# Output weights and output tiles split inside attention, and four waits of the next stages re-placed

### What is the reference?

```
for i in range(2):
    a = rmsnorm(h, mix_norm_g[i])
    mix = nsa(a, w_in, ...) if i == 0 else stick_breaking(a, sb_w_in, sb_w_out)
    h = h + mix                    # both mixers end in  o @ w_out
    a = rmsnorm(h, ffn_norm_g[i])
    h = h + (silu(a @ w1) * (a @ w3)) @ w2
return rmsnorm(h, final_norm_g)
```

### Which lines change?

Six things are done. (1) In the last group of attention, ScalarE and VectorE also split the weights of output strips 0 and 1 and six of the eight tiles of attention's output (0, 1, 2, 4, 5, 6), as extra steps at given units. (2) The last emptying of attention's output banks goes from the attention block to the start of the middle block, where tiles 3 and 7 are split; TensorE takes these two last in each output strip. (3) In the middle block each weight strip is split three strips ahead of its use in place of two. (4) Query pieces 0 and 1 are split during the last feed-forward chunk of the middle block in place of its end. (5) The clearing of `klo` goes to the middle block, and pieces 2 and 3 go between the small clears of the next one. (6) In the first pair of stick-breaking attention, strip(1, 1) is multiplied before the first scores, and turn(0, 1) and turn(0, 2) after strip(2, 0).

```diff
+LAST_STEPS = {
+    "act": {4: ("weights_high", 0), 6: ("weights_high", 1), 8: ("output_high", 0), 9: ("output_high", 1),
+            10: ("output_high", 2), 11: ("output_high", 4), 12: ("output_high", 5), 21: ("output_high", 6)},
+    "dve": {5: ("weights_low", 0), 7: ("weights_low", 1), 9: ("output_low", 0), 10: ("output_low", 1),
+            11: ("output_low", 2), 12: ("output_low", 4), 13: ("output_low", 5), 22: ("output_low", 6)},
+}
...
-            return s if last else None
+            return s if last and s < 3 * GROUPS - 1 else None
...
+            def weights_high(s):
+                act.wait_ge(w_loaded[s], 16)
+                act.wait_ge(scored, LAST_GROUP)
+                act.wait_ge(k_low, 4 * GROUPS)
+                nc.scalar.copy(hand.weights[s][0], m.W32[:, s].rearrange("p (a b) n -> p a (b n)", a=2)).then_inc(weights_hi, 1)
+
+            def output_high(k):
+                act.wait_ge(summed, NPAIRS * min(k + 1, GROUPS - 1))
+                act.wait_ge(drained, 3 * (k // 2) + (3 if k < 6 else 2))
+                act.wait_ge(k_low, 4 * GROUPS)
+                nc.scalar.copy(hand.o_hi[:, k, LATE.all], m.proj[:, k, LATE.all]).then_inc(outs_hi, 1)
...
+            def weights_low(s):
+                dve.wait_ge(weights_hi, s + 1)
+                nc.vector.tensor_tensor(hand.weights[s][1], m.W32[:, s].rearrange("p (a b) n -> p a (b n)", a=2),
+                                        hand.weights[s][0].bitcast(F32), ALU.subtract).then_inc(weights_lo, 1)
+
+            def output_low(k):
+                dve.wait_ge(outs_hi, (0, 1, 2, 4, 5, 6).index(k) + 1)
+                nc.vector.tensor_tensor(hand.o_lo[:, k, LATE.all], m.proj[:, k, LATE.all],
+                                        hand.o_hi[:, k, LATE.all].bitcast(F32), ALU.subtract).then_inc(outs_lo, 1)
...
-            output_high(0)
-            split_high(0)
-            for k in range(1, 4):
-                output_high(k)
-            split_high(1)
-            for k in range(4, KT):
-                output_high(k)
+            act.sem_inc(high, 2)
+            for dst, hi, lo in last_drains():
+                last = nc.scalar.copy(dst, hi)
+            last.then_inc(last_high, 1)
+            output_high(3)
             split_high(2)
+            act.wait_ge(last_added, 1)
+            output_high(7)
+            split_high(3)
             for s in range(1, N_MIDDLE + 1):
                 kind, c, i = STRIPS[s - 1]
                 last_down = kind == "down" and c == final and i == KT - 1
-                if s != KT + 1 and not last_down:
-                    split_high(s + 2)
+                if s != KT and not last_down:
+                    split_high(s + 3)
...
+                    if c == final and in_chunk(i) in (1, 3):
+                        query_piece_high(in_chunk(i) // 2)
...
-                if last_down:
-                    split_high(s + 2)
-            split_high(N_MIDDLE + 3)
-            query_piece_high(0)
+                    if last_down:
+                        split_high(s + 3)
             act.wait_ge(next_summed, KT - 1)
             nc.scalar.copy(total_hi, next_total).then_inc(next_split, 1)
-            query_piece_high(1)
...
-                if last_down:
-                    split_low(s + 2)
-            split_low(N_MIDDLE + 3)
-            query_piece_low(0)
+                    if last_down:
+                        split_low(s + 3)
             dve.wait_ge(next_split, 1)
             nc.vector.tensor_tensor(total_lo, next_total, total_hi.bitcast(F32), ALU.subtract).then_inc(next_split, 1)
-            query_piece_low(1)
...
-                for k in range(KT):
-                    if not s:
-                        pe.wait_ge(ol, k + 1)
+                for k in (0, 1, 2, 4, 5, 6, 3, 7):
+                    if not s and k in (3, 7):
+                        pe.wait_ge(ol, k // 4 + 1)
                     last = tile_products(s, k, o_hi, o_lo)
...
+            query_piece_low(2)
             nc.vector.memset(prod[:, 0:1], 1.0).then_inc(one, 1)
             nc.vector.memset(vfeat[:, n:nt * P], 0.0).then_inc(one, 1)
+            query_piece_low(3)
             nc.vector.memset(beta[:, :, n:nt * P], 0.0).then_inc(one, 1)
-            for side in range(2):
-                nc.vector.memset(klo[other(side), :, side, :].bitcast(F32), 0.0).then_inc(one, 1)
-            dve.wait_ge(one, 5)
-            for k in range(2, KT):
+            dve.wait_ge(one, 3)
+            for k in range(4, KT):
                 query_piece_low(k)
...
                 strip(j + 1, 0)
                 if not j:
                     turn_queries()
+                    strip(1, 1)
                 else:
+                    if j == 1:
+                        turn(0, 1)
+                        turn(0, 2)
                     products(j - 1, 0)
                     products(j - 1, 1)
...
-                    pe.wait_ge(k_done, j + 2)
+                    pe.wait_ge(k_scaled, j + 2)
...
-                else:
+                elif j:
                     strip(j + 1, 1)
                     turn(j, 1)
                     turn(j, 2)
```

More of the change, by code:

```diff
@@ L2510, with __init__, weight @@
 }
+LAST_GROUP = (GROUPS - 1) * NU
+LAST_STEPS = {
[4 more added lines that the diff above has]
+}
+class Handover:
+    def __init__(self, m, tag):
+        t = SEQ * 4
+        self.o_hi = m.at(f"mohi{tag}", m.big + 8 * t, [P, KT, SEQ], F32R)
+        self.o_lo = m.at(f"molo{tag}", m.big, [P, KT, SEQ], F32R)
+        self.weights = [[m.at(f"hweights{s}{part}{tag}", m.big + (a + 2 * part) * t, [P, 2, SEQ], F32R)[:, :, 0:HALF]
+                         for part in range(2)] for s, a in enumerate((0, 12))]
+    def weight(self, s, part, k):
+        return self.weights[s][part][:, k // 4, (k % 4) * P:(k % 4) * P + P]
 def extra_steps(engine, v):
@@ L2522, in extra_steps @@
         steps.append((step[0], g + 1) + step[1:])
+    if v - LAST_GROUP in LAST_STEPS.get(engine, ()):
+        steps.append(LAST_STEPS[engine][v - LAST_GROUP])
     return steps
@@ L2542, in ring_order, with output_drains, recent_attention @@
     return order
-def recent_attention(nc, m, buf, tag, tables, w_out, w_loaded):
+def output_drains(m, g, k, bank):
+    for par in range(2):
+        rows = slice(HD * par, HD * par + HD)
+        if k == 1:
+            dst = m.proj[rows, 2 * g:2 * g + 2, RECENT.start:RECENT.start + BLK]
+            src = bank[:, 0:2 * P].rearrange("p (j n) -> p j n", j=2)[:, :, par * BLK:par * BLK + BLK]
+        else:
+            dst = m.proj[rows, 2 * g + k // 2, 6 * P:8 * P].rearrange("p (q n) -> p q n", q=2)
+            src = bank.rearrange("p (q a n) -> p q a n", q=2, a=2)[:, :, par]
+        yield dst, src[0:HD], src[HD:P]
+def recent_attention(nc, m, buf, tag, tables, w_out, w_loaded, hand):
     TOTAL = GROUPS * NU
@@ L2553, in recent_attention @@
      maxed, freed, comp_freed, comp_total, q_low, k_low, inverted, drained, rank_in, chain,
-     scaled, comp_prob, comp_gated, pool_chain) = sems(
+     scaled, comp_prob, comp_gated, pool_chain, weights_hi, weights_lo, outs_hi, outs_lo) = sems(
         nc, f"a{tag}", "qextin", "firstin", "gated", "scored", "compscored", "turned", "summed", "exped", "phigh", "compexped",
@@ L2557, in recent_attention @@
         "drained", "rankin", "chain", "scaled", "compprob", "compgated",
-        "poolchain")
+        "poolchain", "weightshigh", "weightslow", "outshigh", "outslow")
     def unit(v):
@@ L2597, in segment_end @@
         s, _, last = segment_of(p)
-        return s if last else None
+        return s if last and s < 3 * GROUPS - 1 else None
     def drains(s):
[L2602 to L2608, removed]
-            else:
-                dst = m.proj[rows, 2 * g + k // 2, 6 * P:8 * P].rearrange("p (q n) -> p q n", q=2)
-                src = bank.rearrange("p (q a n) -> p q a n", q=2, a=2)[:, :, par]
-            yield dst, src[0:HD], src[HD:P]
+        yield from output_drains(m, *divmod(s, 3), out_psum(s))
     with nc.Block() as block:
@@ L2691, in keep_high @@
                 last.then_inc(o_high, 1)
-            steps = {"table": load_table, "q_high": queries_high, "k_high": keys_high, "k_high_again": keys_high_again,
+            def weights_high(s):
[8 more added lines that the diff above has]
+                nc.scalar.copy(hand.o_hi[:, k, LATE.all], m.proj[:, k, LATE.all]).then_inc(outs_hi, 1)
+            steps = {"weights_high": weights_high, "output_high": output_high, "table": load_table, "q_high": queries_high, "k_high": keys_high, "k_high_again": keys_high_again,
                      "comp_exp": comp_exponentials, "comp_keep": comp_turned}
@@ L2895, in add_low @@
                 last.then_inc(drained, 1)
-            steps = {"gates": gates, "comp_scores": comp_biased,
+            def weights_low(s):
[6 more added lines that the diff above has]
+                                        hand.o_hi[:, k, LATE.all].bitcast(F32), ALU.subtract).then_inc(outs_lo, 1)
```

(51 more changed lines are left out.)

### Where does the old version spend its time?

The page is one execution under the profiler, slowest core; times in us unless marked ns, Lnnn a source line. Parts: engine busy times, 40 slices in busy tenths (PEclk is TensorE's granted clock), DMA queues, the critical chain, the costliest instruction groups (busy, mean ns, idle before and its releaser), DMA issues. The chain is left out here.

```text
span 938.9 us, 14833 instructions; the slowest of 8 cores (930.3 to 938.9 us)
## 1 busy us (share of the span) xinstructions
PE 870.8 (93%) x5573; PEld 797.8 (85%) x5573; DVE 642.5 (68%) x1050; ACT 535.1 (57%) x896; POOL 170.4 (18%) x206
## 2 busy tenths in 40 slices
PE   5999999988989899898899999999998898899995
PEld 3878888987979889797899999999997888777774
DVE  3664644556978979886756465555586779688885
ACT  4652524336787877786554334433466656477674
POOL 1000000224565655533340000000020101000000
PEclk9999999996999999999899999999999899899998
DMA  8122324131000000000635567655422456189993
GB/s 249 47 77 79 99 76 125 65 77 42 1 9 1 10 1 1 1 1 1 242 118 178 158 221 251 182 157 165 125 91 90 136 179 224 48 229 314 318 318 122
DMA packets 44720, 113.40 MB, mean 121 GB/s; under 512 B 5716, under 2 KB 6648, under 8 KB 44640
## 3 DMA queue, kind: packets, MB, share of 16 engines
q1 hardware_dynamic: 43280, 110.52, 37.7%
q0 software_dynamic: 1072, 1.69, 0.8%
q10 hardware_dynamic: 288, 0.15, 0.1%
HBM read 111.83 MB, written 0.52 MB: 120 GB/s over the span
## 5 line engine op out<-in xcount | busy, mean ns | idle before, releaser
L147 PE MATMUL PS<-XH,WHI 128*128 128x512 f32 (+3 forms) x340 | 105.4, 347 | 4.9 <-DVE XL L2172 3.7
L3379 PE MATMUL PS<-XH,XL 128*128 128x296 f32 x472 | 107.2, 302 | 1.8 <-DVE XL L3280 1.8
L147 PE MATMUL PS<-XL,WHI 128*128 128x512 f32 (+3 forms) x340 | 102.7, 339 | 0.0
L147 PE MATMUL PS<-XH,WLO 128*128 128x512 f32 (+3 forms) x340 | 102.6, 339 | 0.0
L2885 DVE TENSOR_TENSOR rppr<-PS,rppr 128x384 fp32r<-128x384 f32 (+2 forms) x160 | 85.0, 559 | 15.9 <-ACT rppr L2682 14.5
L329 ACT CAST WHI<-W 128x1024 fp32r<-128x1024 f32 (+1 forms) x37 | 38.3, 1034 | 99.8 <-PE PS L147 73.8
L2682 ACT CAST rppr<-PS 128x384 fp32r<-128x384 f32 (+2 forms) x160 | 74.4, 485 | 35.0 <-PE PS L3006 33.4
L2873 DVE TENSOR_REDUCE rnmr<-PS 128x1 f32<-128x640 f32 (+3 forms) x80 | 76.8, 960 | 13.5 <-PE PS L2995 12.6
L3379 PE MATMUL PS<-XL 128*128 128x296 f32 x280 | 84.4, 301 | 0.0
L3379 PEld LDWEIGHTS PS<-XH,XL 128*128 128x128 f32 x472 | 80.1, 190 | 2.4 <-DVE XL L3280 2.0
L147 PEld LDWEIGHTS PS<-XH,WHI 128*128 128x128 f32 (+1 forms) x340 | 62.7, 190 | 11.7 <-DVE XL L2172 4.5
(11 more groups left out here) (509 smaller groups left out, 2352.6 us busy)
## 6 DMA issues: line engine op xcount, KB each, us to landing
lstridedr<-tail_w SPq DMA_DIRECT2D x69, 512.0 KB, 11.5
W<-w SPq DMA_DIRECT2D x20, 512.0 KB, 4.1
W<-nsa_in SPq DMA_DIRECT2D x17, 512.0 KB, 3.7
W<-sb_in SPq DMA_DIRECT2D x14, 512.0 KB, 3.8
mland2r<-w SPq DMA_DIRECT2D x10, 512.0 KB, 4.2
mland3r<-w SPq DMA_DIRECT2D x10, 512.0 KB, 4.0
mland4r<-w SPq DMA_DIRECT2D x10, 512.0 KB, 4.2
mland5r<-w SPq DMA_DIRECT2D x10, 512.0 KB, 3.7
```

Source lines behind the costliest of these rows:

```text
L147: last = nc.tensor.matmul(out[:, span.psum(part)], w[:, k, :], x[:, k, part], start=(k == 0 and w is whi and x is xh), stop=(k == n - 1 an ...
L3379: last = nc.tensor.matmul(bank(s), w, x[:, k, cols], start=(k == 0 and n_ == 0), stop=(k == depth(s) - 1 and n_ == 2))
```

### What were the times without the change?

| what | value |
|---|---|
| time, median of 3 runs | 988.87 us (937.9 to 1003.8) |
| the profiled execution, its own time | 940.42 us |
| its span on the slowest core (core 4) | 938.9 us |
| spans of the 8 cores | 930.3 to 938.9 us |
| TensorE busy (share of the span) | 870.8 us (93%) |
| VectorE busy | 642.5 us (68%) |
| ScalarE busy | 535.1 us (57%) |
| GpSimd busy | 170.4 us (18%) |
| mean granted TensorE clock, core 4 | 0.969 of full speed |

### What was predicted before the run?

TensorE was taken to bound the kernel where the change acts; about 18 us saved, less 2.5 us of attention delay and 2 us lost, net 13.5 us: 940.4 - 13.5 = 926.9 us, predicted 927 us, range 919 to 938 us.

### Faster or slower?

New time over old: 0.9884, so faster.

The changed kernel takes 927.8 us (median of four runs, 926.4 to 928.6). The ratio to the kernel before is 0.9884, 95% interval 0.9861 to 0.9908, so on some 938.5 us it is 10.9 us (8.6 to 13.0) faster.

A forecast was written before the change was run, and what follows sets the result against it.

The forecast's parts named there:

- Handover: From attention to the middle block: 4.1 us of TensorE's 4.7 us standing saved, and 1.8 us of the clock.
- Attention's extra work: Attention's last group: 4.9 us of weight and output tiles added on VectorE, expected to delay by 2.5 us.
- After the root: Middle block after the root: 1.8 us idle and 1.8 us of clock lost; splitting three ahead was worth 3 us.
- The clock term: After the root: a clock of 0.91 over 20 us, counted as another 1.8 us lost.
- Between the blocks: TensorE idle 3.4 of 7.4 us, clock 0.77; without query pieces ahead of the split sum, 2.4 us and 1.5 us of clock saved.
- The first scores: At the first scores, 3 us of 9.3 idle: strip (1,1) fills the hole, saving 2.3 us and 3 us of clock.
- a loss of 2 us: Another 2 us lost since strip (1,1) no longer fills its old place and some holes only shrink.
- four holes: TensorE loses time only at the handover, after the root, between the blocks and at the first scores; together about 18 us saved.

### Why the prediction failed in several steps although its total came near

**The main cause of the measured gain** is that waits behind the middle block went, and with them the lower clock that followed each. From the end of the middle block to the end of the program the changed kernel is 13.1 us shorter on the mean of the cores. One line is the largest single part of it: TensorE's wait ahead of the tail for key copies that the tail does not read. Put back alone, it stopped TensorE for 3.5 us, lowered the clock behind it on seven cores, and made the mean span 4.0 us and the time 6.1 us longer (934.0 us). With the old order of the first stick pair put back alone the kernel took 929.7 us, 1.9 us longer, and with weights split two strips ahead in place of three 931.0 us, 3.2 us longer. The handover from attention to the middle block, the largest part of the diff, took some of it back: with it undone alone the kernel ran 923.9 us, not 927.8. These four make 7.3 of the 10.9 us. The other 3.6 us have no run of their own; the clearing of `klo`, part (5), was never put back alone.

**The total.** 927 us was forecast, 13.5 us less than 940.4; 927.8 us was measured, 10.9 us less than the 938.5 us of the kernel before, inside the range. That the numbers meet is luck in good part. On the mean of the cores the handover came out 7.0 us worse than forecast and the stretch after the root 3.2 us worse; the wait ahead of the tail, which was in no term, gave 4.4 us, and attention and the stretch between the blocks came out 1.0 and 1.4 us better.

**Handover, forecast 5.9 us saved: this step failed.** It cost 1.1 us. I read that weights and six tiles would be ready and took the hole as gone. The way to the first strip did shrink, by 4.3 us, but the strips then took 5.4 us longer. The step left out was to walk down ScalarE's program behind the two tiles that were not ready: there tile 7's split stands behind the split of a weight strip whose load starts only with the block. ScalarE waited 5.50 us for that load, TensorE 6.28 us for tile 7. With those two splits exchanged and nothing else, the mean span fell by 6.0 us (4.7 us against all four executions of the changed kernel) and the time from 927.8 to 923.8 us. Against the kernel before, the way to the first strip and the strips together are then 4.8 us shorter, so of the 5.9 us 4.8 had been there to take.

**Attention's extra work, forecast 2.5 us lost: about right.** With the handover undone alone, attention ended 2.5 us earlier, and 1.7 us earlier on the average of all kernels with and without the extra steps: a third to a half of the 4.9 us of VectorE work that was added.

**After the root, forecast 3 us saved: this step failed too.** The hole of 1.8 us went, as said, and one of 1.8 us opened ahead of the first key strip, so that the stretch from the root to the end of the block stayed as it was (218.4 and 218.5 us). The reason is the pace of the last strips, which have 18 matmuls each. The timeline of VectorE and GpSimd there in the changed kernel:

```profile
688.06 0.53 DVE L3380 SCALAR_TENSOR_TENSOR XL<-H,gains,XH 128x296 fp32r<-128x296 f32 x1 [0.99 <-ACT XH L3260]
...
692.57 0.51 DVE L3380 SCALAR_TENSOR_TENSOR XL<-H,gains,XH 128x296 fp32r<-128x296 f32 x1
...
694.89 0.52 DVE L3380 SCALAR_TENSOR_TENSOR XL<-H,gains,XH 128x296 fp32r<-128x296 f32 x1
695.16 0.94 POOL L3323 TENSOR_TENSOR mroomr<-mroomr 128x296 f32<-128x296 f32 x1 [1.39 <-ACT mroomr L3266]
697.48 1.16 DVE L3380 SCALAR_TENSOR_TENSOR XL<-H,gains,XH 128x296 fp32r<-128x296 f32 x1
697.48 0.83 POOL L3323 TENSOR_TENSOR mroomr<-mroomr 128x296 f32<-128x296 f32 x1 [1.39 <-ACT mroomr L3266]
700.57 1.14 DVE L3380 SCALAR_TENSOR_TENSOR XL<-H,gains,XH 128x296 fp32r<-128x296 f32 x1
700.57 0.81 POOL L3323 TENSOR_TENSOR mroomr<-mroomr 128x296 f32<-128x296 f32 x1 [2.26 <-ACT mroomr L3266]
```

A round of VectorE takes 2.3 us while it splits the weights of these short strips, and 3.1 us once it splits a full key strip, when its other pass takes 1.15 in place of 0.52 us. TensorE needs 2.5 us for a strip (18 matmuls of 0.137 us). Three ahead puts one more long round in front of the bank that the key strip waits for, and makes the first round wait 0.99 us for ScalarE. That two ahead brings the old hole back and takes the new one away was shown by a run; that these two delays make up its 1.8 us is only read off the timeline. The clock term was mis-sized as well: I took the low clock of one core, but of the eight only three had it after the root (0.83 over 10 us), the others 1.00.

**Between the blocks, forecast 3.9 us saved: right in direction, wrong in reason.** It was 5.3 us, of which 2.3 us are the clock (query matmuls 10.8 in place of 13.1 us). I had given it to the query pieces. Put back alone they cost 1.1 us in this stretch and nothing in the time; splitting two strips ahead alone costs 2.7 us in it, 1.3 of them a wait for the sum and 1.4 the lower clock in the query matmuls. The remaining 1.5 us have no run of their own. It is a reading that the two waits of the kernel before together let its clock fall on all cores (core 4):

```profile
PE PS L3428 <- DVE mroomrr L3363: 2.4, 1, 2.4
PE PS L4608 <- DVEq L4504: 1.0, 1, 1.0
```

**The first scores, forecast 5.3 us saved less a loss of 2 us: nearly right.** With the old order put back alone the way from the query matmuls to the tail is 2.5 us longer, against 3.3 forecast: the wait of 2.3 us returns, but the low clock behind it costs 1.6 us and not 3. The clock was again read from one core: in the kernel before it was low for 6.8 us there and on one other core, and for 3.4 us on the other six.

**The wait ahead of the tail: the term that was missing.** The forecast held that TensorE loses time in four holes only; there was a fifth. The changed wait ahead of the tail stood in the diff, its hole of 3.5 us was the longest wait of the stick stage, and no term of the sum had it. Put back alone it cost 3.3 us of waiting and 1.0 us of lower clock, which is most of what the handover had missed by.

### What carries over to other kernels?

When work is moved ahead so that an engine can start at once, follow each operand that is still missing down the program of the engine that makes it, and see what stands ahead of it there: here a ready tile behind a load cost 5 to 6 us, and exchanging two lines gave them back. Read every changed wait of a diff, however small, against the list of waits; one changed token was worth 6.1 us of the time, while the handover with its 16 new steps lost 3.9 us. And follow a wait that goes to the next point where the same two engines meet, since it may only have moved.

### What did the hardware show?

The clock answers to holes of two microseconds, but not each time. After the handover's hole it fell on all eight cores (4.7 us in the kernel before, 4.5 us and more in the changed one). After 3.5 us ahead of the tail it fell on seven with that wait put back, after 2.3 us before the scores on seven with the old order put back, after 1.8 us ahead of the key strip on four of the changed kernel, and after 1.8 us at the root on three of the kernel before and on six of the run with two ahead. Early in the tail a wait of 1.4 us stands in every kernel; behind it the clock fell on seven cores before and on four in the changed kernel. What the same wait costs is thus not one number: with the query pieces split at the block's end again, three cores waited 1.3 us for the sum and ran the query matmuls at 1.00, and with splits two ahead all eight waited as long, and seven ran them at 0.72. What decides between these was not found. The Trainium skill, "TensorE: Matmul & The Clock Gate", section "Part 1: The HAM clock gate", says that the clock has two states and that the lower is the default, lifted by how busy TensorE has been of late; the granted clocks here agree: none but 1.00 and 0.50 is on record, and in the stretches looked at the clock fell only behind holes.

VectorE's pass of 0.52 us took 1.14 to 1.16 us whenever it started together with an addition of GpSimd (0.81 to 0.83 us), and 0.51 to 0.52 us when it started 0.27 us ahead of one, on all cores of the kernels before and after. By the Trainium skill, "SBUF — State Buffer", section "SBUF: two separate sides", the two engines have a pair of ports in common, which one instruction takes whole while the other waits. The trace agrees for this pass in direction; the time of the two together, 1.15 us, is less than the sum of their lengths alone (0.52 and 0.82 us).

The load of weight strip 2 took 3.8 to 4.9 us from issue to landing before, and 5.0 to 6.8 us in the changed kernel, by core, though the same four loads are issued in the same order at the start of the block. It goes with the handover: without it the mean of the cores is 4.3 us (before) and 4.4 us (handover undone), and 5.1 to 5.9 us in the six kernels that have it. In those the sixth load of the block is issued 2.3 to 4.3 us after strip 2's, and 5.0 us after it in the two others. Whether that is the reason was not tested.
